# State-space decays bounded by a minimum on VectorE, and causal scores masked once a group

## The diff under test

TensorE no longer adds the mask to the decay rows, so entries above the diagonal, where the difference of cumulative decays is positive, are no longer pushed to a large negative number. Instead VectorE reads the rows from PSUM, adds the bias (minus the key's cumulative decay), takes the minimum with 0 and writes to SBUF; ScalarE's exponential then works in place there, in two instructions a head for three. The scores of a group, which ScalarE copied from PSUM, are now read by VectorE, which multiplies their diagonal blocks with a triangle of ones and zeros and copies the rest. In VectorE's order both come right behind `low_ahead`, ahead of the convolution. Two constant tiles and the instructions that make them go.

```diff
--- before.py
+++ after.py
@@ -220,7 +220,7 @@
         coef = sb("coef", [128, 3, 2])
         hd_in = sb("hd_in", [SH, 16 * (SB + 1)])
         h_dec = sb("h_dec", [128, 16 * (SB + 1)])
-        ident_r, causal, head_pick = w_rest[0][:, 0:128], w_rest[0][:, 128:320], w_rest[0][:, 320:352]
+        head_pick = w_rest[0][:, 0:32]
         bt = w_rest[1][:, 0:384].rearrange("p (c n) -> p c n", n=SN)
         grown, grown_in = w_rest[2][:, 0:256], w_rest[3][:, 0:256]
         n_t = sb("n_t", [128, 8, SB])
@@ -1089,9 +1089,7 @@
                         pe.wait_ge(S["w_exp"], n - 1)
                     elif e == 1:
                         pe.wait_ge(S["bt_read"], gr + 1)
-                    mm(x[:, 0:448], head_pick[64:128, n:n + 1].to_broadcast([64, 128]), cum_rows[64:128, :], True, False)
-                    mm(x[:, 0:128], ident_r, causal[:, 0:128], False, False)
-                    mm(x[:, 256:448], ident_r, causal[:, 0:192], False, True).then_inc(S["cb_bc"], 1)
+                    mm(x[:, 0:448], head_pick[64:128, n:n + 1].to_broadcast([64, 128]), cum_rows[64:128, :]).then_inc(S["cb_bc"], 1)
 
             def head_outputs(gr, i):
                 n = 4 * gr + i
@@ -1637,29 +1635,17 @@
 
             def group_rows(gr):
 
-                if gr > 0:
-                    act.wait_ge(S["w_ready"], 4 * gr)
-                act.wait_ge(S["cb_mm"], gr + 1)
-                ch.inc(copy(cbm[:, 0:384], banks[3][:, 0:384]))
-                copy(cbm[0:64, 384:448], banks[3][0:64, 384:448]).then_inc(S["cb_read"], 1)
                 act.wait_ge(S["bt_mm"], gr + 1)
                 ch.inc(copy(bt[:, 0:2, :], aux[1][:, 0:256].rearrange("p (a b) -> p a b", b=128)))
                 copy(bt[0:64, 2, :], aux[1][0:64, 256:384]).then_inc(S["bt_read"], 1)
 
             def head_weights(gr, i):
-                if i < 2 and gr > 0:
-                    act.wait_ge(S["y_mm"], 4 * gr - 2 + i + 1)
-                    if i == 0:
-                        act.wait_ge(row_sent, 16 * gr)
-                elif i >= 2:
-                    act.wait_ge(S["y_mm"], 4 * gr + i - 1)
                 for e in range(2):
                     h = 8 * gr + 2 * i + e
                     w = w_int[:, i % 2, 448 * e:448 * (e + 1)]
-                    act.wait_ge(S["cb_bc"], h + 1)
-                    ch.inc(nc.scalar.activation(w[:, 0:256], aux[e][:, 0:256], ACT.Exp, bias=g3[:, 0, 4 + h:5 + h]))
-                    ch.inc(nc.scalar.activation(w[:, 256:384], aux[e][:, 256:384], ACT.Exp, bias=g3[:, 1, 4 + h:5 + h]))
-                    nc.scalar.activation(w[0:64, 384:448], aux[e][0:64, 384:448], ACT.Exp, bias=g3[0:64, 2, 4 + h:5 + h]).then_inc(S["w_exp"], 1)
+                    act.wait_ge(S["w_arg"], MH + h + 1)
+                    ch.inc(nc.scalar.activation(w[:, 0:384], w[:, 0:384], ACT.Exp))
+                    nc.scalar.activation(w[0:64, 384:448], w[0:64, 384:448], ACT.Exp).then_inc(S["w_exp"], 1)
 
             def old_states(gr, j):
 
@@ -2199,11 +2185,7 @@
 
             def parameters():
 
-                ch.inc(V.tensor_copy(ident_r, ident[:, :]))
-                ch.inc(V.tensor_copy(causal[:, 0:128], neg_p[:, 0:128]))
                 ch.inc(V.memset(sp2[64:128, 2, :], 0.0))
-                ch.inc(V.tensor_scalar(causal[64:128, 128:192], ones[64:128, 0:64], 0.0, None, ALU.mult))
-                ch.inc(V.tensor_copy(causal[0:64, 128:192], neg_s[:, :]))
                 ch.inc(V.tensor_tensor(head_pick[64:128, :], ident[64:128, 64:96], ident[64:128, 96:128], ALU.add))
                 ch.inc(V.tensor_reduce(parity2[:, :], ident[0:32, 0:32].rearrange("p (t e) -> p e t", e=2), AX.X, ALU.add))
                 ch.settle()
@@ -2281,6 +2263,33 @@
                 V.tensor_tensor(grown_in[0:SH, :].rearrange("p (t a b) -> p t a b", a=2, b=32), grown_rows.unsqueeze(1).to_broadcast([SH, 4, 2, 32]),
                                 tile_of_head[:, 4 * gr:4 * gr + 4].unsqueeze(2).unsqueeze(3).to_broadcast([SH, 4, 2, 32]), ALU.mult).then_inc(S["spread_in"], 1)
 
+            def arguments(gr, i):
+
+                if i < 2 and gr > 0:
+                    dve.wait_ge(S["y_mm"], 4 * gr - 2 + i + 1)
+                    if i == 0:
+                        dve.wait_ge(row_sent, 16 * gr)
+                elif i >= 2:
+                    dve.wait_ge(S["y_mm"], 4 * gr + i - 1)
+                for e in range(2):
+                    h = 8 * gr + 2 * i + e
+                    w = w_int[:, i % 2, 448 * e:448 * (e + 1)]
+                    dve.wait_ge(S["cb_bc"], h + 1)
+                    ch.inc(V.tensor_scalar(w[:, 0:256], aux[e][:, 0:256], g3[:, 0, 4 + h:5 + h], 0.0, ALU.add, ALU.min))
+                    ch.inc(V.tensor_scalar(w[:, 256:384], aux[e][:, 256:384], g3[:, 1, 4 + h:5 + h], 0.0, ALU.add, ALU.min))
+                    V.tensor_scalar(w[0:64, 384:448], aux[e][0:64, 384:448], g3[0:64, 2, 4 + h:5 + h], 0.0, ALU.add, ALU.min).then_inc(S["w_arg"], 1)
+
+            def masked_scores(gr):
+
+                dve.wait_ge(S["cb_mm"], gr + 1)
+                if gr > 0:
+                    dve.wait_ge(S["w_ready"], 4 * gr)
+                b = banks[3]
+                ch.inc(V.tensor_tensor(cbm[:, 0:128], b[:, 0:128], tri[:, 0:128], ALU.mult))
+                ch.inc(V.tensor_copy(cbm[:, 128:256], b[:, 128:256]))
+                ch.inc(V.tensor_tensor(cbm[:, 256:384], b[:, 256:384], tri[:, 0:128], ALU.mult))
+                V.tensor_tensor(cbm[0:64, 384:448], b[0:64, 384:448], tri_s[:, 0:64], ALU.mult).then_inc(S["cb_read"], 1)
+
             def weights(gr, i):
                 dve.wait_ge(S["w_exp"], 8 * gr + 2 * i + 2)
                 if i == 0:
@@ -2327,6 +2336,10 @@
             for gr in range(SG):
                 for i, u in enumerate(phase_units(gr)):
                     low_ahead(u)
+                    if i == 0:
+                        masked_scores(gr)
+                    if i < 4:
+                        arguments(gr, i)
                     if u.name == "xbc":
                         conv(u, pad2, 3, acc2, 216, 240, 24)
                     if i == 0:
```

## The computation

```python
def step(h, inp):
    xc, dtc, bc, cc = inp
    cum = jnp.cumsum(dtc * A, axis=1)              # A < 0, dt > 0: cum falls with time
    lmat = jnp.exp(jnp.where(mask, cum[:, :, None] - cum[:, None, :], -jnp.inf))
    xdt = xc * dtc[..., None]
    cb = jnp.einsum('btgn,bsgn->btsg', cc, bc)     # scores, one matrix a group
    y = (jnp.einsum('btsg,btsge,bsgep->btgep', cb, lmat, xdt)
         + jnp.exp(cum)[..., None] * jnp.einsum('btgn,bgepn->btgep', cc, h))
```

## Baseline

| | |
|---|---|
| median of 3 runs | 1436.12 us (1432.69 to 1439.61) |
| profiled execution, its own time | 1435.53 us |
| its span in the profile | 1433.8 us |
| busy: TensorE, its weight loads | 1329.5 us (93%), 1199.7 us (84%) |
| busy: VectorE | 771.7 us (54%) |
| busy: ScalarE | 610.6 us (43%) |
| busy: GpSimd | 146.4 us (10%) |
| mean granted TensorE clock | 0.962 of full speed |

### One profiled run, no edit

How to read it: one execution, slowest core, us unless ns; L and a number is a source line. 1 busy time by engine, 2 the same in 40 slices (tenths; PEclk the granted TensorE clock), 3 DMA queues, 4 the chain that set the end, 5 groups by cost and what they waited for, 6 DMA issues and landing times. The chain is left out here.

```text
span 1433.8 us, 22800 instructions
## 1 busy us (share of the span) xinstructions
PE 1329.5 (93%) x9262; PEld 1199.7 (84%) x9262; DVE 771.7 (54%) x1344; ACT 610.6 (43%) x1070; POOL 146.4 (10%) x282
## 2 busy tenths in 40 slices
PE   5699999997989987888999999999999879999997
PEld 2599999995988855557998878888999879999997
DVE  0544444436975555554368666855365464555542
ACT  3433334224546443434345554544463244333333
POOL 3000000000320011110013121111100010000000
PEclk9799999998999998999999999999999999999999
DMA  9566666764433377893463354463334353544441
GB/s 277 196 206 220 221 218 204 232 228 147 147 95 89 128 269 260 274 319 102 147 206 118 111 162 140 133 196 114 114 102 133 132 176 119 177 147 138 142 144 56
DMA packets 258606, 241.54 MB, mean 168 GB/s; under 512 B 8399, under 2 KB 242215, under 8 KB 258454
## 3 DMA queue, kind: packets, MB, share of 16 engines
q1 hardware_dynamic: 249198, 211.00, 47.2%
q0 software_dynamic: 8832, 28.91, 5.7%
q10 hardware_dynamic: 472, 0.17, 0.0%
HBM read 209.84 MB, written 30.21 MB: 167 GB/s over the span
## 5 line engine op out<-in xcount | busy, mean ns | idle before, releaser
L1817 DVE TENSOR_TENSOR w_lo<-ring,w_hi 128x1024 fp32r<-128x1024 f32 (+1 forms) x264 | 336.1, 1274 | 510.5 <-ACT w_hi L1302 509.4
L1302 ACT ACTIVATE w_hi<-ring 128x1024 fp32r<-128x1024 f32 (+1 forms) x264 | 289.4, 1097 | 604.0 <-PE bank L659 597.2
L659 PE MATMUL bank<-u_hi,w_hi 128*128 128x320 f32 x1536 | 278.6, 325 | 24.7 <-ACT u_hi L1334 19.6
L659 PEld LDWEIGHTS bank<-u_hi,w_hi 128*128 128x128 f32 x1536 | 239.8, 194 | 43.4 <-issue 27.6
L659 PE MATMUL bank<-u_lo,w_hi 128*128 128x320 f32 x1536 | 263.2, 315 | 0.0
L659 PE MATMUL bank<-u_hi,w_lo 128*128 128x320 f32 x1536 | 258.4, 311 | 0.0
L659 PEld LDWEIGHTS bank<-u_lo,w_hi 128*128 128x128 f32 x1536 | 240.2, 193 | 0.0
L659 PEld LDWEIGHTS bank<-u_hi,w_lo 128*128 128x128 f32 x1536 | 235.6, 189 | 0.0
L563 POOL TENSOR_TENSOR arena<-arena 128x320 f32<-128x320 f32 x24 | 20.9, 871 | 653.3 <-ACT arena L1314 640.5
L659 PE MATMUL bank<-arena 32*128 32x128 f32 (+6 forms) x600 | 63.8, 376 | 22.3 <-DMA arena<-in_state_mlstm_C 18.5
L656 PE MATMUL aux<-ident,arena 128*128 128x128 f32 (+5 forms) x389 | 58.6, 274 | 11.3 <-ACT arena L1353 8.9
(11 more groups left out here) (327 smaller groups left out, 1514.9 us busy)
## 6 DMA issues: line engine op xcount, KB each, us to landing
ring<-in_w_in SPq DMA_DIRECT2D x52, 1024.0 KB, 5.2
ring<-in_ff_w SPq DMA_DIRECT2D x44, 1024.0 KB, 5.2
ring<-in_ada_w SPq DMA_DIRECT2D x36, 1024.0 KB, 7.3
ring<-in_ff_w SPq DMA_DIRECT2D x32, 704.0 KB, 4.5
arena<-in_state_mlstm_C SPq DMA_DIRECT2D x32, 512.0 KB, 4.5
out_s_C<-arena POOLq DMA_DIRECT2D x32, 512.0 KB, 4.8
ring<-in_w_pa SPq DMA_DIRECT2D x8, 1024.0 KB, 5.4
arena<-in_state_ssm SPq DMA_DIRECT2D x32, 256.0 KB, 3.7
```

Source lines behind the costliest of these rows:

```text
L659: return nc.tensor.matmul(dst, lhs, rhs, start=first, stop=last)
L1302: nc.scalar.activation(w_hi[v.split_no % 2][:, 0:v.kc, :], panel_part(v), ACT.Copy).then_inc(S["hi_done"], 1)
L1817: V.tensor_tensor(w_lo[r][:, 0:v.kc, :], panel_part(v), w_hi[r][:, 0:v.kc, :].bitcast(FP32), ALU.subtract)\
```

## Expected

TensorE was taken to set the state-space stage's pace, VectorE nearly as full in each group's first four units. Three groups cost 14 us, some 3 absorbed, last gains 2.5: +9 on 1436, so 1445 us, range 1432 to 1453.

## Timing with the edit

Run time went up by 0.91%.

| | before | changed |
|---|---|---|
| median, first comparison | 1436.11 us (4 runs) | 1451.95 us (1446.02 to 1455.05, 4 runs) |
| ratio, 95% interval | | 1.0091 (1.0061 to 1.012) |
| profiled execution, its own time; its span | 1435.53; 1433.8 us | 1455.05; 1453.3 us |
| busy: TensorE, VectorE, ScalarE | 1329.5, 771.7, 610.6 us | 1328.6, 800.1, 604.1 us |
| mean granted TensorE clock | 0.962 | 0.956 |

The changed kernel is slower by about 1%. The ratio is an estimate of its own over the runs and not the quotient of the two medians, which here would be 1.011. VectorE has 28 us more work. TensorE has 64 matmuls fewer and yet nearly the same busy time.

What follows compares the result with a forecast made beforehand.

Steps and rivals of the forecast that it cites:

- The added work is 1.65 us a pair and 7.6 us a group: On VectorE: three bounded sums a head, 6.6 us a group, plus 1.0 us for masked scores, ahead of the convolution.
- The estimates of 0.37, 0.26 and 0.20 us: Estimated VectorE times of the bounded sums of 256, 128 and 64 columns, from measured operations of 344 and 256 columns.
- Slack of 0.6 us and 2.4 us of idle time against 7.6 us: Group's last weights, done at 866.78 and taken at 867.37, become ready at 872.0; TensorE waits, 4.6 us later than before.
- The light second half of a group gives nothing back: VectorE's light second half of each group recovers none of the delay, since TensorE works through it at its old pace.
- The last group, without convolutions, gains 2.5 us: The last state-space group, having no convolutions on VectorE, was to get about 2.5 us shorter.
- In the first group some 3 us are absorbed: The first state-space group also waits for state loads, so some 3 us of its delay may be absorbed.
- The mask products make 12 us: Two mask products a head leave TensorE: 0.40 us a head, about 12 us over 32 heads.
- the strongest other way was 1424 us: Sums overlap or VectorE's lag hides behind TensorE's later work; 12 us come off. Faster by over 0.5%: chance 0.10.

## Looking back

### Why the prediction was right in its direction, and where it missed

The forecast was 1445 us (1432 to 1453) for a kernel at 1436; it measured 1451.95 us, and 1449.66 us in a second comparison, ratios of 1.0091 (1.0061 to 1.012) and 1.0071 (1.0046 to 1.0096). Direction and range held, the first median only 1 us inside the range; the size was put too low. One execution of the changed kernel was profiled in each comparison. What follows calls them the first and the second trace, and sets both against the one trace of the kernel before.

The main cause: VectorE's added work, 7.2 to 7.4 us a group, lies ahead of the head weights that TensorE needs one unit later, and in the three groups where VectorE also has convolutions it had no such slack. TensorE's wait for those weights, which the profile of before does not list, is 15.9 us in the first trace and 15.4 us in the second. The four state-space groups took 236.9 us before and 248.1 and 248.0 us with the change. It was shown by taking the work away: with VectorE's three sums a head cut to one of 8 columns, the hand-over to ScalarE and the order unchanged, and ScalarE's exponential reading PSUM as before the change, the four groups took 231.8 us, and the kernel took 1433.38 us beside 1434.41 us for the kernel before. With the sums moved behind the convolution, same work, it took 1452.23 us: another place gains nothing. With the mask products put back on TensorE beside VectorE's new work it took 1450.6 us, 1 us more than the changed kernel, and the three groups with convolutions took 190.8 us for 193.0: there TensorE's own work does not set the pace.

Point by point:

- *The added work is 1.65 us a pair and 7.6 us a group.* Right: a pair's six sums took 1.69 us, and VectorE's busy time in a group rose by 7.2 to 7.4 us. The estimates of 0.37, 0.26 and 0.20 us hold for the spacing of the sums (0.40, 0.26 and 0.19 us) and not for their durations (469, 334 and 265 ns), which overlap.
- *Slack of 0.6 us and 2.4 us of idle time against 7.6 us, so TensorE takes the last pair of each group with convolutions 4.6 us later.* Right in mechanism. In the third group of the first trace it was 4.5 us later; in the second group 6.0 us, as slow dense products at its head made VectorE start 1.5 us later. The groups as a whole took +5.2, +5.0 and +3.6 us in the first trace and +2.9, +5.1 and +5.7 us in the second.
- *The light second half of a group gives nothing back.* It gave about 0.9 us: the stretch from the last pair to the group's end in the third group took 25.15 us for 26.07. Before, TensorE waited 0.93 us there for VectorE's outputs, and that wait is gone.
- *The last group, without convolutions, gains 2.5 us.* Right: 57.6 us became 55.0 us in both traces.
- *In the first group some 3 us are absorbed.* This is the step that failed. The first group lost 5.2 us in one trace and 2.9 us in the other, where the term allowed 1.6. The idle time that was to absorb it is no slack: TensorE's long waits in the trace of before are there for ScalarE (1.77, 1.48 and 1.48 us), none is put down to state loads, and they stayed (1.78, 1.48 and 1.76 us in the first trace).
- *The clock.* The sum had no term for it. The second and third group ran at a granted clock of 1.00 before and of 0.95 and 0.97 after (0.95 and 0.95 in the second trace). Length times the missing share bounds what it can have cost over all four groups: (1 - 0.93) x 69.4 + 0.05 x 62.6 + 0.03 x 61.1 = 9.8 us, where before it was 0.03 x 64.2 = 1.9 us. TensorE's busy and idle times give the same figure another way. Over the four groups its idle time (length less busy time) rose by 16.0 us, from 9.5 to 25.5. The products that went are worth 3.2 us of busy time a group, by the last group, which ran at full clock both times (56.44 and 53.25 us), so 12.8 us; yet busy time fell by only 4.8 us, from 227.4 to 222.6. So slow passes took 8.0 us more than before, and 16.0 - 12.8 + 8.0 = 11.2 us is the loss. The second trace gives 16.2, 12.8 and 7.7 us. That is not the time which a full clock would give back: slow passes that end in a wait only shorten the wait. Shown to have cost time are the 1.5 us at the head of the second group; how much of the rest did is open. The Trainium skill, "TensorE: Matmul & The Clock Gate", section "Terms", reckons the penalty as the throttled time times the share of pulses held back, half of it at 1.2 GHz. The trace comes near: eight dense products in a stretch with a granted clock of 0.50 took 2.50 us for 1.44, so 0.42 of the time was lost.
- *The mask products make 12 us, and the strongest other way was 1424 us.* The 12 us were right as a term: with the products out and two of four convolution passes left out on VectorE the four groups took 224.3 us for 236.9. But with the products out and nothing else changed the kernel took 1433.97 us for 1436.73, ratio 0.9967 (0.9943 to 0.999). The second and third group nearly kept their old length (58.6 and 57.1 us for 57.6 and 57.5): TensorE waited 1.2 us more in each, and slow passes took another 3.2 and 1.7 us. So even free of charge on VectorE the change would have come to about 1434 us and not to 1424 us; one of the ten runs did take 1425.37 us, with the highest granted clock of them (0.966).

In sum the terms of the four groups made 8 to 9 us, and both traces have 11. The rest of the difference between the spans lies outside the stage. In the first trace it is 6.0 us ahead of the stage, which did not come back in the second and is chance; 4.3 us in the stretch right behind it, where the second trace has 2.2; and -2.0 us further on, where the second has -0.4. The sum had no term for what lies outside, and whether the change has a part in it is open.

### What to carry to other kernels

Before moving work from the busiest engine to one that looks half idle, cut the profile into the stretches where the two hand work to each other: VectorE was at 54% over the span, but had 0.6 us of slack in the group that was looked at. Work taken off the pace-setter gains only until the next engine in the loop sets the pace, so price both sides of the move against the same slack. And add a term for the clock, since a wait of 1.76 us on TensorE was followed by passes slower by 1.6 us. Ask of each slow pass whether another engine waits for it: at the head of a group it delayed the whole chain, ahead of a wait for VectorE it need not.

### What the runs showed of the hardware

- The granted clock fell after some short waits, and not after others as long. With a wait of 1.76 us, behind one of 0.46 us, the next 16 dense products took 2.39 + 1.96 us, against 1.44 + 1.34 us at 2.4 GHz. With a wait of 1.71 us later in the same group they took 1.43 + 1.34 us. With only the two mask products a head left out of the kernel before, TensorE waited for VectorE 5.9 us in the whole stage, and its second group still had a clock of 0.94.
- TensorE's clock also fell behind work that was no wait. In the stretch behind the groups, 48 products of one column each, back to back, were followed by slow dense products in the kernel before, at a granted clock of 0.97 over the 48 and of 0.50 in the stretch behind them:

```profile
1016.82 4.97 PE L659 MATMUL aux<-ones,arena 128*128 128x1 f32 x48
1021.72 2.50 PE L659 MATMUL bank<-u_hi,w_hi 128*128 128x320 f32 x8
1024.02 1.68 PE L659 MATMUL bank<-u_lo,w_hi 128*128 128x320 f32 x8
```

  All eight traces have the 2.50 us behind these 48. In the changed kernel's first trace the slow spell lasted over all three sets of the unit (2.50, 2.33 and 2.14 us). The stretch of the kernel in which it lies took 75.0 us there and 72.9 us in the second trace, for 70.7 us before.
- On VectorE, sums that read PSUM took 469, 334 and 265 ns for 256, 128 and 64 columns, but started only 0.40, 0.26 and 0.19 us apart. For work in a queue the spacing is the price, not the duration.
